# One transfer for all constants, seven frame buffers, and value tails with buffers of their own in an eight-core encoder step

## The chip, the cores and the metric

The kernel runs on 8 cores of one Trainium2 chip. Every core runs the same program on its own 1024 new frames of one long stream and on 2 of 16 short running streams. The metric is the device time in microseconds (us) of the slowest core. Lower is better.

## What is computed

A two-layer encoder with D = 2048. Layer 0 is sliding-window attention with a gate, layer 1 is a Conformer convolution module; each is followed by a layer norm of `alpha * x + mixer(x)`. The change touches layer 0 alone:

```
h = x @ w_in                                  # 2048 -> 2048 q, 512 k, 512 v, 2048 gate
q, k = partial_rope(q), partial_rope(k)       # first 16 of each head's 64 dims
p = sink_probs(q k^T / 8 over this chunk and the two before it)
y = ((p @ v) * silu(g)) @ w_out
return y, k[:, S - wc:], v[:, S - wc:]        # the newest keys and values are outputs too
```

## The kernel before, in words

Every engine has its own instruction stream, written out from one list of events (`EV`, made by `stage_a`). Semaphores tie the streams together. The events of the first 140 us are:

- `("x", p)` for frame tiles p = 0 to 9 (128 frames each): TensorE transposes the tile, 16 blocks of 128x128, into `psT` (L671), and ScalarE (even p, L852) or VectorE (odd p, L1077) copies it to `B1`. There is one `psT`, so tile p + 1 waits for the copy of tile p.
- `("tok", "k", i)`: a key tile. TensorE does 16 matmuls of 512 columns into `psA` (L621), ScalarE copies `psA` to `t32` (L864), VectorE rotates it in place (L1098 to L1104), GpSimd casts it to `t16` (L1314), and at a `flush` event TensorE transposes two such tiles into `psQ` (L697). The order is x0, k0, x1, x2, k1, x3, k2, x4, k3 and so on.
- `("tok", "v", i)`: a value tile; ScalarE copies it straight to `V` (L858). For the last two tiles VectorE also copies `psA` to `t32` in f32 (L1087), and SyncE stores that to `nv_p` and `nv_s`.
- `("tok", "q", j, i)`: 36 query tiles, between them the attention of earlier items. Then come gates, the output projection and layer 1.

Weights of the projection come in blocks of 512 columns, each in two halves (`load_wa(b, half)`, L1272) into one of three buffers `Wc`. The first 8 matmuls of a block wait for half 0, the other 8 for half 1. Weights and frames are both loaded by GpSimd (POOL), whose stream also holds the casts; constants, and all stores, are issued by SyncE (SP). `psA` has two buffers, so TensorE may start a tile only when the tile two before it has been copied out. `t32` has two buffers as well.

Three places matter here. Frame tiles have three buffers (`xb16`), so `load_xb(p + 3)` waits until tile p has been transposed. ScalarE begins with a wait for the nine constant transfers (`const_ld`, 144 = 9 x 16). And the keys' and the values' tails are stored from the same two `t32` buffers under one semaphore `kv_st`, so the copy of a query tile waits for all eight stores:

```
                    if kind == "q":
                        act.wait_ge(kv_st, 128)
                    act.activation(out=t32[r % 2][:], in_=psA[c % 2][:], func=AF.Copy).then_inc(proj_act, 1)
```

Of the kernel before, what the change touches and what calls it, by code (L numbers as in the profile page):

```python
# [11 lines left out]
NCORES = 8  # L12
ALPHA = float((2.0 * 2) ** 0.25)
# [7 lines left out]
GATE_BLOCKS = ((160, 368), (528, 368), (896, 368))  # L21

# [137 lines left out]
def build_nc():  # L160
# [14 lines left out]
    cosd = din("cosd", [128, 80])  # L175
    sind = din("sind", [128, 80])
    kmAd = din("kmA", [128, 24])
    kmBd = din("kmB", [128, 24])
    hvd = din("hv", [128, 1])
    sinkd = din("sinkl", [128, 16])  # L180
# [5 lines left out]
    bpolyd = din("bpoly", [128, 64])  # L186
    clgd = din("clg", [128, 16])
    clbd = din("clb", [128, 16])
# [36 lines left out]
    cosT, _ = sb("cosT", [128, 10, 8], F32)  # L225
    sinT, _ = sb("sinT", [128, 10, 8], F32)
    kmA, _ = sb("kmAs", [128, 24], F32)
    kmB, _ = sb("kmBs", [128, 24], F32)
    hv, _ = sb("hvs", [128, 1], F32)
    esk, _ = sb("esk", [128, 16], F32)  # L230
    epst, _ = sb("epst", [128, 1], F32)
    bpoly, _ = sb("bpolys", [128, 64], F32)
    clg, _ = sb("clgs", [128, 16], F32)
    clb, _ = sb("clbs", [128, 16], F32)
# [25 lines left out]
    assert p <= TOP  # L260
    p = px
# [141 lines left out]
    xb_ld = [sem("xb_ld%d" % i) for i in range(3)]  # L403
# [14 lines left out]
    kv_st, cache_st, ut_st = sem("kv_st"), sem("cache_st"), sem("ut_st")  # L418
# [56 lines left out]
    def sync_engine():  # L475
        sp.dma_start(out=ident32[:], in_=identd).then_inc(ident_ld, 16)
        for dst, src in ((cosT[:].rearrange("p a b -> p (a b)"), cosd),
                         (sinT[:].rearrange("p a b -> p (a b)"), sind), (kmA[:], kmAd), (kmB[:], kmBd),
                         (hv[:], hvd), (esk[:], sinkd), (bpoly[:], bpolyd), (clg[:], clgd), (clb[:], clbd)):
            sp.dma_start(out=dst, in_=src).then_inc(const_ld, 16)  # L480

        sp.wait_ge(rot_dve, 9)
        sp.dma_start(out=nk_p[0:64, :], in_=t32[0][64:128, :]).then_inc(kv_st, 16)
        sp.wait_ge(rot_dve, 10)
        sp.dma_start(out=nk_p[64:128, :], in_=t32[1][0:64, :]).then_inc(kv_st, 16)
        for b in range(2):
            sp.dma_start(out=nk_s[b, 112:128, :], in_=t32[1][64 + 32 * b:80 + 32 * b, :]).then_inc(kv_st, 16)
# [4 lines left out]
        sp.dma_start(out=nv_p[64:128, :], in_=t32[1][0:64, :]).then_inc(kv_st, 16)  # L492
        for b in range(2):
            sp.dma_start(out=nv_s[b, 112:128, :], in_=t32[1][64 + 32 * b:80 + 32 * b, :]).then_inc(kv_st, 16)
# [6 lines left out]
        sp.wait_ge(kv_st, 128)  # L501
# [96 lines left out]
        sp.wait_ge(kv_st, 128)  # L598
# [11 lines left out]
    def tensor_engine():  # L610
# [53 lines left out]
        for ev in EV:  # L664
            if ev[0] == "x":
                p = ev[1]
                pe.wait_ge(xb_ld[p % 3], 16 * (p // 3 + 1))
                if p >= 1:
                    pe.wait_ge(*((xT_act, p // 2 + 1) if p % 2 else (xT_dve, p // 2)))
                for kk in range(16):  # L670
                    ins = pe.transpose(out=psT[:, kk * 128:(kk + 1) * 128],  # L671
                                       in_=xb16[p % 3][:, kk * 128:(kk + 1) * 128], identity=identb[:])
# [169 lines left out]
    def scalar_engine():  # L842
        act.wait_ge(const_ld, 144)
# [4 lines left out]
        for ev in EV:  # L848
# [5 lines left out]
            elif ev[0] == "tok":  # L854
# [202 lines left out]
    def vector_engine():  # L1057
# [15 lines left out]
        for ev in EV:  # L1073
# [5 lines left out]
            elif ev[0] == "tok":  # L1079
                _, c, t, kind, j, i, r, _ = ev  # L1080
                dve.wait_ge(proj_act, t + 1)
                if kind == "v":

                    if i >= 8:
                        dve.wait_ge(q16_pool, 10)
                        dve.wait_ge(kv_st, 64)
                        dve.tensor_copy(out=t32[i - 8][:], in_=psA[c % 2][:]).then_inc(vtail_dve, 1)  # L1087
                    continue

                if r == 0:  # L1090
                    dve.wait_ge(const_ld, 144)
# [192 lines left out]
    def gpsimd_engine():  # L1284
        def load_xb(p):
            pool.dma_start(out=xb16[p % 3][:], in_=xcat[p * 128:(p + 1) * 128, :]).then_inc(xb_ld[p % 3], 16)
# [6 lines left out]
        load_wa(0, 0)  # L1293
# [253 lines left out]
```

## Time and profile before

| | us |
|---|---|
| median of 3 runs | 1189.37 (1188.51 to 1192.06) |
| the profiled execution, its own time | 1187.58 |
| its span, from the first to the last instruction of the slowest core (core 6) | 1186.5 |
| spans of cores 0, 3, 4, 6 | 1185.7, 1186.4, 1185.0, 1186.5 |
| spans of cores 1, 2, 5, 7 | 1170.8, 1171.5, 1167.3, 1169.6 |
| TensorE (PE) busy on core 6 | 1113.5 |

A span is counted from a core's own first instruction. Times in the rows below start there too. PE is TensorE's matmul stream, DVE VectorE, ACT ScalarE, POOL GpSimd, SP SyncE. In a timeline row the square bracket holds the idle time of that engine ahead of the row, and what ended it. The landing time of a transfer counts from the start of its issue.

### The profile page before, as it was taken

The numbers are of one execution on the slowest core, as the hardware profiler recorded it, in microseconds if no ns is written. First come the engines' busy times: TensorE is split into PE (matmuls) and PEld (weight loads), VectorE is DVE, ScalarE is ACT, GpSimd is POOL, SyncE is SP. The second block draws the span as 40 slices with busy tenths as digits, with TensorE's granted clock in tenths as the row PEclk, the third lists the DMA queues.
The fourth block names the chain that finished last, engine by engine and source line by source line (L and its number), as shares of the span: only waits on it lengthen the run. The fifth ranks groups of instructions, "written<-read, shape, count | busy, mean of one in ns | idle before, by whom it ended". The sixth has DMA issues, their size and how long they took to land.

```text
span 1186.5 us, 20776 instructions; the slowest of 8 cores (1167.3 to 1186.5 us)
## 1 busy us (share of the span) xinstructions
PE 1113.5 (94%) x7168; PEld 625.3 (53%) x7168; DVE 594.0 (50%) x1119; ACT 437.6 (37%) x918; POOL 348.8 (29%) x315
## 2 busy tenths in 40 slices
PE   2899799999999999999999999999999999669996
PEld 1454344444555564444556666666666666424442
DVE  1320367666888825777512322332222226379996
ACT  1211256665655411222312222222222223457773
POOL 1320111121333231000003334443333348126565
PEclk9999899999999999999999999999999999979998
DMA  9995640436940495343644986676555564962334
GB/s 131 132 165 77 116 70 4 72 45 100 142 74 6 67 244 103 142 147 137 145 74 81 133 151 107 107 124 116 95 96 94 98 109 99 175 206 96 113 116 155
DMA packets 104305, 132.40 MB, mean 112 GB/s; under 512 B 6574, under 2 KB 93230, under 8 KB 99150
## 3 DMA queue, kind: packets, MB, share of 16 engines
q0 software_dynamic: 66448, 69.54, 39.5%
q1 hardware_dynamic: 37756, 61.54, 16.7%
q8 instruction: 60, 0.98, 0.3%
q14 instruction: 41, 0.34, 0.1%
HBM read 172.03 MB, written 29.70 MB: 170 GB/s over the span
## 4 chain that ended last, share of the span: by engine, by line
PE 81%; DMA 6%; DVE 6%; issue 4%; ACT 2%; POOL 0%; SPq 0%; DVEq 0%; ACTq 0%; POOLq 0%
PE psA L621 26%; PE pC L733 10%; PE pa L750 10%; PE pg L750 10%; PE pb L750 10%; PE pc L762 5%; DMA xb<-xcat 4%; PE pE L837 2%; PE pS L639 2%; DMA cs<-cst 2%; PE pOD L657 1%; DVE x32e L1033 1%; DVE zt L1241 1%; ACT zt L985 1%; PE psQ L697 1%
## 5 line engine op out<-in xcount | busy, mean ns | idle before, releaser
L621 PE MATMUL psA<-W,B 128*128 128x512 bf16 x896 | 210.0, 389 | 16.4 <-ACT B L852 11.3
L621 PEld LDWEIGHTS psA<-W,B 128*128 128x128 bf16 x896 | 85.5, 100 | 122.9 <-issue 34.1
L1352 POOL TENSOR_TENSOR E<-cmask,wpolys 128x1152 bf16<-128x1152 bf16 x64 | 133.9, 2122 | 3.0 <-PE pc L762 2.6
L750 PE MATMUL pa<-x1T,cw 128*128 128x368 bf16 (+1 forms) x768 | 127.5, 319 | 0.3 <-issue 0.3
L750 PE MATMUL pb<-x1T,cw 128*128 128x368 bf16 (+1 forms) x768 | 125.8, 316 | 0.0
L621 PE MATMUL psA<-B,W 128*128 128x368 bf16 x768 | 125.8, 319 | 0.0
L750 PE MATMUL pg<-x1T,cw 128*128 128x368 bf16 (+1 forms) x768 | 125.5, 316 | 0.0
L837 PE MATMUL pE<-Wk,G 128*128 128x512 bf16 x448 | 99.5, 385 | 5.0 <-DVE x32e L1033 4.8
L750 PEld LDWEIGHTS pa<-x1T,cw 128*128 128x128 bf16 x768 | 75.2, 98 | 43.4 <-issue 0.4
L750 PEld LDWEIGHTS pb<-x1T,cw 128*128 128x128 bf16 x768 | 74.7, 97 | 42.4
L621 PEld LDWEIGHTS psA<-B,W 128*128 128x128 bf16 x768 | 72.3, 98 | 46.8 <-issue 6.1
L750 PEld LDWEIGHTS pg<-x1T,cw 128*128 128x128 bf16 x768 | 74.7, 97 | 41.5
L1143 DVE RECIPROCAL rD<-Dsb 128x256 f32<-128x256 f32 (+1 forms) x55 | 89.2, 1622 | 9.7 <-DVE Dsb L1132 9.6
L1179 DVE SCALAR_TENSOR_TENSOR S<-pc,bpolys,S 128x280 f32<-128x280 f32 x64 | 32.6, 509 | 115.2 <-ACT sq L945 114.7
L1314 POOL CAST t<-t 128x512 bf16<-128x512 f32 x46 | 28.3, 616 | 208.4 <-DVE t L1104 208.4
L930 ACT ACTIVATE sig<-pb 128x368 f32<-128x368 f32 (+1 forms) x48 | 22.7, 473 | 168.0 <-PE pb L750 167.9
L762 PE MATMUL pc<-Up,E 128*128 128x280 bf16 x576 | 79.1, 282 | 3.1 <-DVE S L1179 2.9
L1165 DVE SCALAR_TENSOR_TENSOR Ust<-sig,pa 128x368 bf16<-128x368 f32 x32 | 17.2, 537 | 121.9 <-ACT sig L930 121.9
L837 PEld LDWEIGHTS pE<-Wk,G 128*128 128x128 bf16 x448 | 44.0, 99 | 60.8 <-issue 10.3
L1181 DVE TENSOR_TENSOR S<-S,sq 128x280 f32<-128x280 f32 x64 | 73.6, 1150 | 0.0
L1320 POOL TENSOR_TENSOR B<-tg,B 128x368 bf16<-128x368 f32 x48 | 42.4, 883 | 102.5 <-DVE tg L1121 102.5
L882 ACT ACTIVATE P<-pS,kmBs 128x256 bf16<-128x256 f32 (+1 forms) x152 | 70.7, 465 | 0.0
(152 smaller groups left out, 1491.1 us busy)
## 6 DMA issues: line engine op xcount, KB each, us to landing
cw<-cwin POOLq DMA_DIRECT2D x16, 1536.0 KB, 13.7
W<-wina POOLq DMA_DIRECT2D x20, 1024.0 KB, 16.1
x32c<-xcat SPq DMA_DIRECT2D x9, 1024.0 KB, 5.7
x1s<-x32c SPq DMA_DIRECT2D x9, 1024.0 KB, 3.9
x32e<-x1s SPq DMA_DIRECT2D x8, 1024.0 KB, 5.4
y_p<-x32e SPq DMA_DIRECT2D x8, 1024.0 KB, 3.9
xb<-xcat POOLq DMA_DIRECT2D x10, 512.0 KB, 11.9
us<-Ust SPq DMA_DIRECT2D x64, 72.0 KB, 5.9
```

The source lines that it names most:

```text
L621: ins = pe.matmul(psA[c % 2][:, 0:cols], lhsT=lhsT(kk), rhs=rhs(kk), start=(kk == 0), stop=(kk == 15))
L733: ins = pe.matmul(pC[(g + 2) % 6][0:m, :], lhsT=B2[:, kk, c0:c0 + m], rhs=W[:, kk, :], start=(kk == 0), stop=(kk == 15))
L750: ins = pe.matmul(phases(p[it % 2], n), lhsT=cw[ct % 2][:, kk, col * 128:(col + 1) * 128], rhs=x1T[:, kk, :, t0:t0 + n], start=(kk == 0), ...
L762: ins = pe.matmul(pc[k % 2][:, 0:NC], lhsT=E4[k % NE][:, 4 * (8 - j):4 * (8 - j) + 4, :], rhs=Up[ct % 3][:, b, j:j + NC], start=(j == 0), ...
L837: ins = pe.matmul(pE[cg][0:m, :], lhsT=h_tile(kk), rhs=Wk[kk][:, cg * 512:(cg + 1) * 512], start=(kk == 0), stop=(kk == 15))
L882: act.activation(out=P2[k % 2][:, h * n4:(h + 1) * n4], in_=pS[u % 3][:, 256:256 + n4], func=AF.Exp, bias=kmB[:, bcol:bcol + 1], scale=0.1 ...
L1143: dve.reciprocal(out=rD[:, 0:n4], in_=Dsb[:, 0:n4]).then_inc(rcp_dve, 1)
L1179: dve.scalar_tensor_tensor(out=S1[:], in0=pc[k % 2][:, 0:NC], scalar=bpoly[:, k:k + 1], in1=S1[:], op0=OP.add, op1=OP.add).then_inc(s1_dve, 1)
L1181: dve.tensor_tensor(out=S2[:], in0=S2[:], in1=sq[k % 2][:], op=OP.add).then_inc(s2_dve, 1)
L1314: pool.tensor_copy(out=t16[r % 4][:], in_=t32[r % 2][:]).then_inc(q16_pool, 1)
L1320: pool.tensor_tensor(out=att, in0=tg[m % 2][:, 0:n], in1=att, op=OP.mult).then_inc(gated_pool, 1)
L1352: pool.tensor_tensor(out=E4[k % NE][:], in0=cmask[:].unsqueeze(1).broadcast_to([128, 36, 32]), in1=wpoly[:, k, :].unsqueeze(2).broadcast_t ...
```

## The change

All nine constant tensors become one DRAM tensor `consts` of 321 columns, loaded by one transfer of 128 rows of 1284 bytes. Frame tiles get seven buffers, four of them in memory that later holds a weight block (`W5c`), and the first seven loads are issued in one row, the second of them between the two halves of weight block 0. Weight blocks 1 and 2 are issued behind the last frame load, ahead of every cast. The values' tails go to two buffers `vt` of their own, and `kv_st` is split into `k_st` and `v_st`; a query tile's copy waits only for the key stores.

```diff
+NX = 7
+CONST_AT = tuple(itertools.accumulate((0, 80, 80, 24, 24, 1, 16, 64, 16, 16)))
...
+    xb16 += [sb("xb16_%d" % i, [128, 2048], BF, pc0 - 16384 + 4096 * (i - 3))[0] for i in range(3, NX)]
+    vt = [sb("vt%d" % i, [128, 512], F32, pc0 - 16384 + 2048 * i)[0] for i in range(2)]
...
         sp.dma_start(out=ident32[:], in_=identd).then_inc(ident_ld, 16)
-        for dst, src in ((cosT[:].rearrange("p a b -> p (a b)"), cosd),
-                         (sinT[:].rearrange("p a b -> p (a b)"), sind), (kmA[:], kmAd), (kmB[:], kmBd),
-                         (hv[:], hvd), (esk[:], sinkd), (bpoly[:], bpolyd), (clg[:], clgd), (clb[:], clbd)):
-            sp.dma_start(out=dst, in_=src).then_inc(const_ld, 16)
+        sp.dma_start(out=consts[:], in_=constd).then_inc(const_ld, 16)
...
         sp.wait_ge(vtail_dve, 1)
-        sp.dma_start(out=nv_p[0:64, :], in_=t32[0][64:128, :]).then_inc(kv_st, 16)
+        sp.dma_start(out=nv_p[0:64, :], in_=vt[0][64:128, :]).then_inc(v_st, 16)
...
     def scalar_engine():
-        act.wait_ge(const_ld, 144)
+        act.wait_ge(const_ld, 16)
...
                     if kind == "q":
-                        act.wait_ge(kv_st, 128)
+                        act.wait_ge(k_st, 64)
...
                     if i >= 8:
-                        dve.wait_ge(q16_pool, 10)
-                        dve.wait_ge(kv_st, 64)
-                        dve.tensor_copy(out=t32[i - 8][:], in_=psA[c % 2][:]).then_inc(vtail_dve, 1)
+                        dve.tensor_copy(out=vt[i - 8][:], in_=psA[c % 2][:]).then_inc(vtail_dve, 1)
...
         load_xb(0)
         load_wa(0, 0)
+        load_xb(1)
         load_wa(0, 1)
-        load_xb(1)
-        load_xb(2)
+        for p in range(2, NX):
+            load_xb(p)
+        for p in range(NX, 10):
+            pool.wait_ge(xT_pe, p - NX + 1)
+            load_xb(p)
+        for b in (1, 2):
+            load_wa(b, 0)
+            load_wa(b, 1)
         for ev in EV:
-            if ev[0] == "x":
-                p = ev[1]
-                if p + 3 < 10:
-                    pool.wait_ge(xT_pe, p + 1)
-                    load_xb(p + 3)
-                if p == 3:
-                    load_wa(1, 0)
-                if p == 6:
-                    load_wa(1, 1)
-                    load_wa(2, 0)
-                    load_wa(2, 1)
...
                 if b == 5:
+                    pool.wait_ge(v_st, 64)
+                    load_wo(3)
```

On GpSimd, at the start of the program, these rows stood behind the load of frame tile 0 (`xb_0`); `W_45`, `W_46` and `W_47` are weight buffers 0, 1 and 2, and a row of `W` is one half of a block unless it says x2:

```order
L1272 DMA W_45<-wina 128x8x512 x2
L1286 DMA xb_1_78<-xcat 128x2048
L1286 DMA xb_2_79<-xcat 128x2048
L1286 DMA xb_0_77<-xcat 128x2048 [waits xT_pe]
L1314 CAST t_0_71<-t_0_69 128x512 [waits rot_dve]
L1286 DMA xb_1_78<-xcat 128x2048 [waits xT_pe]
L1286 DMA xb_2_79<-xcat 128x2048 [waits xT_pe]
L1314 CAST t_1_72<-t_1_70 128x512 [waits rot_dve]
L1286 DMA xb_0_77<-xcat 128x2048 [waits xT_pe]
L1272 DMA W_46<-wina 128x8x512
```

At the same place of the changed kernel, on GpSimd, stand these:

```order
L1262 DMA W_45<-wina 128x8x512
L1276 DMA xb_1_70<-xcat 128x2048
L1262 DMA W_45<-wina 128x8x512
L1276 DMA xb_2_71<-xcat 128x2048
L1276 DMA xb_3_72<-xcat 128x2048
L1276 DMA xb_4_73<-xcat 128x2048
L1276 DMA xb_5_74<-xcat 128x2048
L1276 DMA xb_6_75<-xcat 128x2048
L1276 DMA xb_0_69<-xcat 128x2048 [waits xT_pe]
L1276 DMA xb_1_70<-xcat 128x2048 [waits xT_pe]
L1276 DMA xb_2_71<-xcat 128x2048 [waits xT_pe]
L1262 DMA W_46<-wina 128x8x512 x2
```

Both halves of `W_47` follow, and then the first cast. The load of tile 1 moved ahead of the second half of weight block 0, and four weight halves moved from behind later casts to ahead of the first one.

On VectorE, around the copies of the last two value tiles (`t_0_69` and `t_1_70` are `t32`), stood:

```order
L1115 COPY KT<-psQ 128x4x128 [waits proj_act,qT_pe]
L1115 COPY KT<-psQ 128x4x128
L1087 COPY t_0_69<-psA 128x512 [waits proj_act,q16_pool,kv_st]
L1115 COPY KTc<-psQ 128x4x128 [waits qT_pe]
L1115 COPY KTc<-psQ 128x4x128
L1087 COPY t_1_70<-psA 128x512 [waits proj_act,q16_pool,kv_st]
L1098 TENSOR_TENSOR rtmp<-t_0_69,cosT 128x64 [waits proj_act,rot_dve]
```

At the same place of VectorE's program stand now:

```order
L1105 COPY KT<-psQ 128x4x128 [waits proj_act,qT_pe]
L1105 COPY KT<-psQ 128x4x128
L1077 COPY vt_76<-psA 128x512 [waits proj_act]
L1105 COPY KTc<-psQ 128x4x128 [waits qT_pe]
L1105 COPY KTc<-psQ 128x4x128
L1077 COPY vt_77<-psA 128x512 [waits proj_act]
L1088 TENSOR_TENSOR rtmp<-t_0_61,consts_sb 128x64 [waits proj_act,rot_dve]
```

Nothing moved here; the two copies write other buffers and wait for less.

## Rows read from the trace of the kernel before

**Rows 1.** The page: busy time, and the chain that ended last, by engine.
```profile
PE 1113.5 (94%) x7168; PEld 625.3 (53%) x7168; DVE 594.0 (50%) x1119; ACT 437.6 (37%) x918; POOL 348.8 (29%) x315
PE 81%; DMA 6%; DVE 6%; issue 4%; ACT 2%; POOL 0%; SPq 0%; DVEq 0%; ACTq 0%; POOLq 0%
```

**Rows 2.** Timeline of PE on core 6, 0 to 60 us: start, length.
```profile
10.36 1.86 PE L671 MATMUL psT<-identb,xb 128*128 128x128 bf16 x16 [10.36 <-DMA xb<-xcat]
23.48 5.20 PE L621 MATMUL psA<-W,B 128*128 128x512 bf16 x16 [11.26 <-ACT B L852]
29.30 1.05 PE L671 MATMUL psT<-identb,xb 128*128 128x128 bf16 x16 [0.62 <-DMA xb<-xcat]
39.37 3.62 PE L621 MATMUL psA<-W,B 128*128 128x512 bf16 x16
```

**Rows 3.** Timeline of ACT on core 6, 19 to 67 us.
```profile
19.64 1.28 ACT L844 ACT_TABLE_LOAD   x1 [19.64 <-DMA clbs<-clb]
47.93 0.60 ACT L864 ACTIVATE t<-psA 128x512 f32<-128x512 f32 x1 [1.63 <-PE psA L621]
52.28 0.60 ACT L864 ACTIVATE t<-psA 128x512 f32<-128x512 f32 x1 [3.75 <-PE psA L621]
57.07 0.60 ACT L864 ACTIVATE t<-psA 128x512 f32<-128x512 f32 x1 [1.63 <-PE psA L621]
66.72 0.60 ACT L864 ACTIVATE t<-psA 128x512 f32<-128x512 f32 x1 [9.05 <-PE psA L621]
```

**Rows 4.** Weight loads issued by 4 us, and frame tiles 1 and 2: landing times.
```profile
L1272 POOL DMA_DIRECT2D W<-wina x2: 883/894/905, 2.3 to 3.2; - x2
DMA to landing us min/median/max: 17.8/20.4/23.0
...
L1286 POOL DMA_DIRECT2D xb<-xcat x2: 571/573/575, 4.1 to 4.6; - x2
DMA to landing us min/median/max: 25.0/26.3/27.6
```

**Rows 5.** DMA view of 10 to 15 us, then of 15 to 20 us.
```profile
DMA packets 1024, 0.57 MB, mean 114 GB/s; under 512 B 507, under 2 KB 1024, under 8 KB 1024
...
DMA packets 1036, 0.82 MB, mean 163 GB/s; under 512 B 255, under 2 KB 1036, under 8 KB 1036
```

**Rows 6.** PE on core 6, frame tile 7 and what follows it.
```profile
60.38 1.47 PE L671 MATMUL psT<-identb,xb 128*128 128x128 bf16 x16 [3.47 <-DMA xb<-xcat]
61.65 4.91 PE L621 MATMUL psA<-W,B 128*128 128x512 bf16 x16
```

**Rows 7.** ACT, then PE, on core 6 where the first query tiles begin.
```profile
111.23 0.60 ACT L858 ACTIVATE V<-psA 128x512 bf16<-128x512 f32 x1 [2.86 <-PE psA L621]
115.13 0.60 ACT L858 ACTIVATE V<-psA 128x512 bf16<-128x512 f32 x1 [3.30 <-PE psA L621]
126.36 1.08 ACT L864 ACTIVATE t<-psA 128x512 f32<-128x512 f32 x2 [10.64 <-DMA nv_s<-t]
133.59 0.60 ACT L864 ACTIVATE t<-psA 128x512 f32<-128x512 f32 x1 [6.14 <-PE psA L621]
127.10 6.28 PE L621 MATMUL psA<-W,B 128*128 128x512 bf16 x16 [5.17 <-ACT t L864]
```

**Rows 8.** POOL on core 6: the first and a later cast, then three weight halves.
```profile
30.78 0.61 POOL L1314 CAST t<-t 128x512 bf16<-128x512 f32 x1 [17.48 <-DVE t L1104]
50.34 0.62 POOL L1314 CAST t<-t 128x512 bf16<-128x512 f32 x1 [4.10 <-DVE t L1104]
55.42 2.67 POOL L1272 DMA_DIRECT2D W<-wina  x3
```

**Rows 9.** Waits of PE on core 5, 0 to 160 us: total, times, longest.
```profile
PE psA L621 <- ACT t L864: 2.8, 1, 2.8
```

**Rows 10.** Waits of PE from 1000 us on: core 6, then core 5.
```profile
PE pE L827 <- DMA Wk<-cwout: 5.7, 1, 5.7
...
PE pE L827 <- DMA Wk<-cwout: 10.1, 1, 10.1
```

More of the change, by code:

```diff
@@ L1 @@
+import itertools
 import numpy as np
@@ L21 @@
 GATE_BLOCKS = ((160, 368), (528, 368), (896, 368))
+CONST_AT = tuple(itertools.accumulate((0, 80, 80, 24, 24, 1, 16, 64, 16, 16)))
+NCONST = CONST_AT[-1]
 W_ORDER = (4, 5, 0, 1, 2, 3, 6, 7, 8, 9)
@@ L174, in build_nc @@
     cwout = din("cwout", [2048, 2048])
[L175 to L180, printed above, removed]
+    constd = din("consts", [128, NCONST])
     ckd = din("ck", [2, 128, 512])
@@ L224, in build_nc @@
     cmask, _ = sb("cmask", [128, 32], BF)
[L225 to L230, printed above, removed]
+    consts, _ = sb("consts_sb", [128, NCONST], F32)
+    cosT, sinT, kmA, kmB, hv, esk, bpoly, clg, clb = (consts[:, a:b] for a, b in zip(CONST_AT, CONST_AT[1:]))
+    cosT, sinT = (t.rearrange("p (a b) -> p a b", b=8) for t in (cosT, sinT))
     epst, _ = sb("epst", [128, 1], F32)
-    bpoly, _ = sb("bpolys", [128, 64], F32)
-    clg, _ = sb("clgs", [128, 16], F32)
-    clb, _ = sb("clbs", [128, 16], F32)
     base = top["at"]
@@ L402, in build_nc @@
         sem(x) for x in ("ident_ld", "const_ld", "lnc_ld", "lne_ld", "lnb_ld", "vc_ld", "st_ld", "wp_ld"))
-    xb_ld = [sem("xb_ld%d" % i) for i in range(3)]
+    xb_ld = [sem("xb_ld%d" % i) for i in range(NX)]
     wa_ld = [sem("wa_ld%d" % i) for i in range(3)]
@@ L500, in sync_engine @@
         sp.wait_ge(og_dve, NI)
-        sp.wait_ge(kv_st, 128)
+        sp.wait_ge(k_st, 64)
+        sp.wait_ge(v_st, 64)
         sp.dma_start(out=lnGc[:], in_=plgd[0]).then_inc(lnc_ld, 16)
@@ L597, in sync_engine @@
                 load_xe(n + 3)
-        sp.wait_ge(kv_st, 128)
+        sp.wait_ge(k_st, 64)
+        sp.wait_ge(v_st, 64)
         sp.wait_ge(cache_st, 96)
@@ L1293, in gpsimd_engine @@
         load_wa(0, 0)
+        load_xb(1)
         load_wa(0, 1)
-        load_xb(1)
-        load_xb(2)
-        for ev in EV:
-            if ev[0] == "x":
-                p = ev[1]
-                if p + 3 < 10:
-                    pool.wait_ge(xT_pe, p + 1)
-                    load_xb(p + 3)
-                if p == 3:
-                    load_wa(1, 0)
-                if p == 6:
-                    load_wa(1, 1)
-                    load_wa(2, 0)
-                    load_wa(2, 1)
-            elif ev[0] == "tok" and ev[3] != "v":
+        for p in range(2, NX):
[6 more added lines that the diff above has]
+            load_wa(b, 1)
+        for ev in EV:
+            if ev[0] == "tok" and ev[3] != "v":
                 _, c, t, kind, j, i, r, _ = ev
@@ L1332, in gpsimd_engine @@
                     load_wa(b + 3, 1)
-                if b in (4, 5):
-                    load_wo(b - 2)
+                if b == 4:
+                    load_wo(2)
+                if b == 5:
+                    pool.wait_ge(v_st, 64)
+                    load_wo(3)
                 if b in (7, 8):
```

28 lines of the change are left out of this document (12 added, 16 removed).

## The prediction

> **What bounds the kernel now.** I read the page first. TensorE is busy for 1113.5 us of a span of 1186.5, and it holds 81% of the chain that ended last [rows 1]. So a change that adds or removes no matmul can win only where TensorE stands still, and at most about 73 us. I looked next at the spans of the cores: cores 0, 3, 4 and 6 take about 1186 us, the other four 1167 to 1171. The metric is the slowest core, so what matters is what the change does on the slow four, and I work on core 6. The change edits the first 140 us. I read TensorE's timeline there, then ScalarE's, then the landing times of the transfers that they wait for. TensorE stands still at three places that the edits touch.
>
> The first is the start. TensorE transposes frame tile 0 at 10.36 us, then idles 11.26 us until its copy by ScalarE is done, and begins key tile 0 at 23.48 [rows 2]. ScalarE waited up to 19.64 for the last of nine constant transfers, and then loaded its table, before it could start that copy [rows 3]. The second is frame tile 7, at 60.38: the wait is 3.47 us for its transfer [rows 6]. The third is at 127.10: 5.17 us for ScalarE's copy of a query tile, which itself had waited 10.64 us for the store of a value tail [rows 7].
>
> **The third place, value tails.** The query copy now waits for the key stores alone, which are over since the key stage, and nothing else holds it. Value tiles follow each other in 3.46 us where no flush stands between them (2.86 of ScalarE's idle time and 0.60 of copy, at 111.23 [rows 7]). None stands ahead of the first three query tiles, so the third would be copied 3 x 3.46 = 10.4 us after the last value tile, at 125.5. It is copied at 133.59 [rows 7], 8.1 us later. TensorE's own rows say the same: 5.17 us of wait, and the 16 matmuls behind it take 6.28 us where a tile without a wait ahead takes 3.62 [rows 2, 7], together 7.8. The granted clock is behind the second part: after the wait TensorE runs for a while at 1.2 GHz instead of 2.4. I take **-8.0 us**. It falls short only if another wait takes the place. The next thing due is the cast of the second query tile, which the flush behind the third needs. From a tile's copy to the end of its cast it takes 3.0 us (47.93 to 50.96 [rows 3, 8]), so copied at 122.0 it is cast by 125.0, half a microsecond ahead of need. VectorE loses two waits and gains none. SyncE's stores still follow in the same order, and nobody waits for them now until the load into `W5c`, behind the last query block.
>
> **The second place, frame tiles.** With seven buffers, tiles 3 to 6 are issued before 9 us (each issue takes 0.57 us [rows 4]) and land in one row behind tile 2, one every 3.1 us (tile 1 at 4.1 + 25.0 = 29.1 us, tile 2 at 4.6 + 27.6 = 32.2 [rows 4]). Key tiles take 4.35 to 4.79 us each (47.93, 52.28, 57.07 [rows 3]). So frames outrun TensorE from there on. Tiles 7 to 9 wait for transposes 0 to 2 only. Tile 7 comes at about 46 us and no longer behind a half of weight block 1. The copy of key tile 6 came 9.65 us after that of tile 5 (66.72 - 57.07 [rows 3]) and would come 4.4 after: **-5.2 us**. It is made of the wait of 3.47, of the transposes and matmuls at the low clock (1.47 for 1.05, and 4.91 for 3.62 [rows 2, 6]), 1.7, together 5.2. The weights stay covered. Seven frames behind tile 2 end at about 52 us, a half block takes 6.1 (26.2 - 20.1 [rows 4]), so block 1 lands at about 58 and 65 and block 2 at 71 and 77. Block 1 is needed at about 77 (66.72 less 3.1, and three more key tiles), block 2 some 35 us later.
>
> GpSimd pays for this. Between the third transpose (about 35 us) and its first cast it issues one frame and four weight halves, 0.57 + 4 x 0.89 = 4.1 us [rows 4, 8]. The first cast stood at 30.78 [rows 8] and moves to about 40. Its result is needed for ScalarE's copy of key tile 2 and for the first flush, both at about 45 (47.93 less one tile, and 2.1 us later by the start below). The second cast would be due at 42 anyway. Cover remains, so I take nothing; without the cover it would cost 4 us once.
>
> **The first place, the start.** Here the edits work against each other. The constants now come as one transfer of 128 x 1284 bytes, 0.164 MB, instead of nine. ScalarE would be free well before 12.2 us, when transpose 0 ends, and tile 0's copy would be done near 14.5. But key tile 0 also needs weight block 0. Its first half landed at 2.3 + 17.8 = 20.1 us and its second at 3.2 + 23.0 = 26.2 [rows 4], while tile 0 ran from 23.48 for 5.20 us to 28.7 [rows 2]. So in the kernel before the constants hid the weights, with 2.5 us to spare on the second half. In the changed kernel frame tile 1 stands ahead of that second half, and that costs what tile 1 cost before: 29.1 - 26.2 = 2.9 us. What the constants give back: in 10 to 15 us, with 507 of 1024 packets under 512 bytes, the rate was 114 GB/s, against 163 in the next 5 us with 255 of them [rows 5]. That is 0.25 MB, 1.5 us, lost in this stretch. The stretch ahead lost some too, and the new transfer takes 0.164 MB / 163 GB/s = 1.0 us of it. I take 1.5 us, between 0 and 3 (twice the stretch). The second half then lands at 26.2 + 2.9 - 1.5 = 27.6. TensorE has done the first 8 matmuls by 22 or 23 and waits again, so it will be at the low clock: half of 6.28 is 3.1 us [rows 7]. Key tile 0 ends at 30.8 instead of 28.7: **+2.1 us**. At the high clock (half of 3.62) it would be +0.7. With no gain from the constants, and the transposes of tile 1 at the low clock as well (1.86 for 1.05 [rows 2]), it would be +4.4. With 3 us from the constants and the high clock it would be -0.8. Behind it the chain is the old one: rotation and copy of tile 1, transposes of tile 2 (landed by 31), key tile 1 at the low clock as before.
>
> The Trainium skill, "DMA: Bandwidth & Descriptors", section "Rules for kernel authors", says to coalesce many small transfers into one large one, since under 64 KB one pays mostly overhead. The trace agrees so far: nine small transfers, issued one behind the other, kept ScalarE until 19.64 us. At the fixed cost of about 2.0 us for a transfer that the page gives in "Anatomy of one DMA", eight fewer would take 16 us off that wait, which is an estimate from the page. The sum would stay as it is, since the weights' second half ends last there.
>
> **The sum.** -8.0 - 5.2 + 2.1 = -11.1 us on core 6. Its own execution took 1187.58 us, its span and 1.1 more; that makes 1176.5. The median of the runs is 1189.37, 1.8 above the profiled one. From it the forecast is **1178.3 us**. Cores 1, 2, 5 and 7 have little to win: core 5 waits only 2.8 us at the third place [rows 9]. They stay at 1168 to 1173 and don't become the slowest.
>
> **The rivals.**
> - The start wins. If the constants cost the DMA engines far more than the rows say, key tile 0 starts at the landing of the first half, at most 3.4 us earlier (23.48 - 20.1 [rows 2, 4]), and the second half isn't late. Then -8.0 - 5.2 - 3.4 = -16.6, 1172.8. Against it: the weights' own bytes at 163 GB/s fill that time. Chance 0.12.
> - The gain is partly given back at the end. The spans of the slow cores are about 15 us longer, so the cores reach the last stage at different times. There core 5 waits 10.1 us for `cwout`, core 6 only 5.7 [rows 10]. If the cores come level, their loads meet, and the longer wait could fall on the slow ones too: up to 10.1 - 5.7 = 4.4 us, 1182.7. For it: it is a wait of TensorE for transfers on both kinds of core. Chance 0.18.
> - The third stall returns as another wait, such as the cast or the weights of block 2, which now land later. Then only -5.2 + 2.1 is left: 1186.3, within 0.3%. Chance 0.07.
> - Slower: GpSimd is held. If its queue took no more transfers than were ever in flight before, the four weight halves issued at 35 us would hold GpSimd until earlier ones have landed, and with it every cast. ScalarE's copy of key tile 2 waits for the first cast, and TensorE can fill the other `psA` buffer but not start key tile 4, due at about 51 us. Were the first cast held until the second half of block 1 lands at 65, tile 4 would start at about 66: 15 us lost, net +4, 1193. It decides from the point where the first cast comes later than about 61 us. Against it: three halves in a row took 2.67 us [rows 8], 0.89 each, no more than the 0.89 of the first two (894 ns in the middle [rows 4]), with others in flight. Chance 0.05.
>
> The forecast keeps 0.58, with a range of its own from 1175 (a start of -0.8) to 1181 (+4.4). Over 0.3% (3.6 us, about what a measurement can tell from no change) faster are the forecast and the first two rivals: 0.88. Same 0.07, slower 0.05. The range reaches to the first rival and past the second: 1172.5 to 1184.5.
>
> **What would show it.** Right: TensorE's wait for ScalarE at 127 us and its wait for frame tile 7 are gone; ScalarE's table load starts before 12 us; key tile 0 pauses between its matmuls 8 and 9 for a half of `W`, and ends near 31; the first cast comes near 40 and nobody waits for it; the third query tile is copied 10.4 us after the last value tile; slow cores' spans near 1176. Wrong: key tile 0 ends before 28 us; a new wait for GpSimd or for weights between 40 and 120 us; core 6's last stage longer by more than 2 us; slow cores that keep their distance to the others for a reason other than these stalls.

## The result, and the profile after

The changed kernel takes 1180.3 us (median of 4 runs, 1178.53 to 1180.84). The kernel before takes 1188.94 us with the run on the same chip added. The ratio is 0.9923, with a 95% interval from 0.9898 to 0.9948. That is 9.1 us less, between 6 and 12. The forecast was 1178.3 us, 11.1 us less. With either kernel some executions run in a slower state, in which part of the cores show a lower granted clock; ratios, and gains in us, are from the others alone, while a median is of all.

The page of the changed kernel shows TensorE's work as before, with a shorter span around it. These are the same two lines as in [rows 1]; the missing matmuls are missing records.

```profile
PE 1104.4 (94%) x7112; PEld 624.3 (53%) x7168; DVE 594.1 (50%) x1119; ACT 437.4 (37%) x918; POOL 348.6 (30%) x315
PE 83%; DVE 6%; issue 4%; DMA 4%; ACT 1%; DVEq 0%; POOL 0%; SPq 0%; ACTq 0%; POOLq 0%
```

The view of the cores is the first surprise: span, then TensorE's mean granted clock.

```profile
core 0: 1175.2 us, clock 0.983
core 1: 1176.9 us, clock 0.983
core 2: 1176.6 us, clock 0.983
core 3: 1170.9 us, clock 0.983
core 4: 1177.5 us, clock 0.982
core 5: 1175.0 us, clock 0.982
core 6: 1175.0 us, clock 0.984
core 7: 1171.1 us, clock 0.988
```

Before there were four cores at about 1186 us and four at about 1169. Now all lie between 1171 and 1177.5. The slow four gained 8 to 15 us (cores 0, 3, 4, 6: 10.5, 15.5, 7.5, 11.5). Cores 1, 2 and 5 lost 5 to 8 us (core 5 went from 1167.3 to 1175.0). Which cores are slow changes from one execution to the next (the last section has the rows), so the two groups say more here than one core compared with itself.

The start of TensorE on core 6 answers to [rows 2]. Columns: start, length, and in brackets the idle time ahead and what ended it.

```profile
9.73 1.86 PE L663 MATMUL psT<-identb,xb 128*128 128x128 bf16 x16 [9.73 <-DMA xb<-xcat]
16.75 3.57 PE L613 MATMUL psA<-W,B 128*128 128x512 bf16 x8 [5.16 <-DMA W<-wina]
26.40 3.57 PE L613 MATMUL psA<-W,B 128*128 128x512 bf16 x8 [6.08 <-DMA W<-wina]
33.21 1.05 PE L663 MATMUL psT<-identb,xb 128*128 128x128 bf16 x16 [1.75 <-DVE B L1069]
34.10 3.62 PE L613 MATMUL psA<-W,B 128*128 128x512 bf16 x16
```

Key tile 0 is cut in two: each half waits for its half of weight block 0. ScalarE answers to [rows 3] and [rows 7]:

```profile
4.63 1.28 ACT L836 ACT_TABLE_LOAD   x1 [4.63 <-DMA consts_sb<-consts]
56.15 0.60 ACT L856 ACTIVATE t<-psA 128x512 f32<-128x512 f32 x1 [1.63 <-PE psA L613]
60.50 0.60 ACT L856 ACTIVATE t<-psA 128x512 f32<-128x512 f32 x1 [3.75 <-PE psA L613]
...
108.91 0.60 ACT L850 ACTIVATE V<-psA 128x512 bf16<-128x512 f32 x1 [3.30 <-PE psA L613]
119.38 0.60 ACT L856 ACTIVATE t<-psA 128x512 f32<-128x512 f32 x1 [2.86 <-PE psA L613]
```

The constants are there at 4.63 us instead of 19.64. The copies of key tiles 5 and 6 are 4.35 us apart, where it was 9.65. The third query tile is copied 10.47 us after the last value tile, where it was 18.46. GpSimd answers to [rows 8]:

```profile
35.33 3.53 POOL L1262 DMA_DIRECT2D W<-wina  x4
38.83 0.66 POOL L1300 CAST t<-t 128x512 bf16<-128x512 f32 x1
```

The four weight halves went out in 3.53 us, and the first cast stood at 38.83. From 30 to 120 us no wait for GpSimd shows on TensorE, ScalarE or VectorE of any core.

The last stage has the second surprise. These rows come from the tile view of `pE`, the last stage's output, first core 6 before and then core 4 after (each the slowest). They hold the stage's first output tile; the times are those of its first and last matmul's start.

```profile
L827 PE MATMUL pE<-Wk,G x64: 376/379/634, 1026.8 to 1055.2; 128*128 128x512 bf16 x64
```

```profile
L819 PE MATMUL pE<-Wk,G x62: 379/379/634, 1013.4 to 1049.9; 128*128 128x512 bf16 x62
```

I call the time from the first matmul of `pE` to the end of the span the last stage. Before, it took 159.7 us on core 6 (1186.5 - 1026.8) and 153.7 on core 5. After, it takes 164.1 us on core 4 (1177.5 - 1013.4) and 160.9 on core 6. So at its beginning the slowest cores were 12 to 13 us ahead of before (1013.4 against 1026.8 or 1025.3), and at the end 9. The waits of TensorE there, on core 4 after, answer to [rows 10]:

```profile
PE pE L819 <- POOL G L1393: 12.3, 2, 8.5
PE pE L819 <- DMA Wk<-cwout: 9.9, 1, 9.9
PE pE L829 <- DVE x32e L1025: 2.7, 4, 1.7
```

Both waits are now long on one core, the one of 9.9 us for `cwout` and the one for GpSimd, which stands behind the return of the convolution's results from DRAM (`Cn`, read from `cs`).

But what sets the length of this stage is on VectorE. Its timeline shows when it gets the results, and when it adds the first output tile to the residual (`x32e`), which frees the banks that the second output tile needs. First core 6 before, then core 4 after:

```profile
1036.99 0.69 DVE L1241 TENSOR_TENSOR zt<-Cn,pR 128x512 f32<-128x512 bf16 x1 [10.44 <-DMA Cn<-cs]
1059.09 0.68 DVE L1033 SCALAR_TENSOR_TENSOR x32e<-x32e,pE 128x512 f32<-128x512 f32 x1
```

```profile
1027.70 0.69 DVE L1231 TENSOR_TENSOR zt<-Cn,pR 128x512 f32<-128x512 bf16 x1 [14.94 <-DMA Cn<-cs]
1049.81 0.68 DVE L1025 SCALAR_TENSOR_TENSOR x32e<-x32e,pE 128x512 f32<-128x512 f32 x1
```

From the results to the first of these adds VectorE takes 22.1 us in both, without a pause for a load. TensorE's second output tile begins 0.9 us behind it, and the span ends 126.5 to 126.8 us later. These three times are the same (22.1, 0.9 to 1.1, 126.3 to 126.9) on all 72 cores of the nine profiles in which `cwout` is loaded whole and in its old place. So the last stage lasts about 149.5 us and the time from its start until the results are back: 10.2 us on core 6 before, 4.2 on core 5, 14.3 on core 4 after. TensorE's wait for `cwout` inside it ends in the shadow of VectorE's work and adds nothing, though on core 4 after by only 0.2 us: core 5 before waited 10.1 us for it [rows 10] and had the shortest last stage.

### The profile page after: what moved, and what is told of

It reads as the page before. It is cut to its first block, busy times and chain, and to the rows that moved or that the text cites. A ratio compares the mean times of both kernels' runs of the same rounds, so it can differ in the third digit from the quotient of the medians.

```text
span 1177.5 us, 20707 instructions; the slowest of 8 cores (1170.9 to 1177.5 us)
## 1 busy us (share of the span) xinstructions
PE 1104.4 (94%) x7112; PEld 624.3 (53%) x7168; DVE 594.1 (50%) x1119; ACT 437.4 (37%) x918; POOL 348.6 (30%) x315
## 4 chain that ended last, share of the span: by engine, by line
PE 83%; DVE 6%; issue 4%; DMA 4%; ACT 1%; DVEq 0%; POOL 0%; SPq 0%; ACTq 0%; POOLq 0%
PE psA L613 27%; PE pC L725 10%; PE pa L742 10%; PE pb L742 10%; PE pg L742 10%; PE pc L754 5%; PE pE L829 2%; PE pS L631 2%; DMA cs<-cst 2%; DMA W<-wina 2%; PE pOD L649 2%; DVE x32e L1025 2%; DVE zt L1231 1%; PE psQ L689 1%; DVE x32e L1035 1%
## 5 line engine op out<-in xcount | busy, mean ns | idle before, releaser
L613 PE MATMUL psA<-W,B 128*128 128x512 bf16 x866 | 203.2, 386 | 13.3 <-DMA W<-wina 10.5
L829 PE MATMUL pE<-Wk,G 128*128 128x512 bf16 x438 | 97.0, 379 | 3.4 <-DVE x32e L1025 2.7
L1169 DVE SCALAR_TENSOR_TENSOR S<-pc,consts_sb,S 128x280 f32<-128x280 f32 x64 | 32.5, 509 | 114.5 <-ACT sq L937 114.1
L874 ACT ACTIVATE P<-pS,consts_sb 128x256 bf16<-128x256 f32 (+1 forms) x152 | 70.6, 464 | 0.0
```

The costliest lines, as they stand in the source:

```text
L613: ins = pe.matmul(psA[c % 2][:, 0:cols], lhsT=lhsT(kk), rhs=rhs(kk), start=(kk == 0), stop=(kk == 15))
L829: ins = pe.matmul(pE[cg][0:m, :], lhsT=h_tile(kk), rhs=Wk[kk][:, cg * 512:(cg + 1) * 512], start=(kk == 0), stop=(kk == 15))
L874: act.activation(out=P2[k % 2][:, h * n4:(h + 1) * n4], in_=pS[u % 3][:, 256:256 + n4], func=AF.Exp, bias=kmB[:, bcol:bcol + 1], scale=0.1 ...
L1169: dve.scalar_tensor_tensor(out=S1[:], in0=pc[k % 2][:, 0:NC], scalar=bpoly[:, k:k + 1], in1=S1[:], op0=OP.add, op1=OP.add).then_inc(s1_dve, 1)
```

## The experiments

The theory after the result: the three edits act as worked out, each at its place; frame tile 1 ahead of the weights costs 2.9 us; and the last stage gives back 2 to 4 us because the cores now arrive there level and share bandwidth. The rivals: the wait for the constants was on the path, and the give-back has nothing to do with the last stage's transfers. All ratios are to the kernel before, run on the same chip in the same rounds. "Trailing" and "leading" name the slow and the fast core of neighbours 0 and 1, 2 and 3, 4 and 5, 6 and 7.

### One edit at a time

**The constants alone.** Edit: `consts` in one transfer, nothing else of the change.

```diff
-        for dst, src in ((cosT[:].rearrange("p a b -> p (a b)"), cosd),
...
-            sp.dma_start(out=dst, in_=src).then_inc(const_ld, 16)
+        sp.dma_start(out=consts[:], in_=constd).then_inc(const_ld, 16)
```

> The kernel before with the constants in one transfer, nothing else. Theory: the constants' wait is not what sets the start; what they give back is time of the DMA engines. In the changed kernel the second half of weight block 0 landed at about 26 us on core 6 with a frame tile ahead of it, where 29.1 was due, so one transfer saves about 2.5 us of transfers. Tile 2 then lands near 29.7 instead of 32.2, key tile 1 starts 2.5 us earlier, and the time falls by 1.5 to 2.5 us, 1186.5 to 1187.5 against 1188.9. Rival: the wait for the constants was on the path; key tile 0 starts and ends 3.4 us earlier and the time falls by 3.4 us or more. The two other stalls (frame tile 7, value tails) stay in either case.

Measured: 1184.6 us against 1186.96, ratio 0.9979 (0.997 to 0.9988), 2.5 us less. TensorE on core 6:

```profile
16.92 3.46 PE L608 MATMUL psA<-W,B 128*128 128x512 bf16 x8 [5.59 <-DMA W<-wina]
23.44 3.50 PE L608 MATMUL psA<-W,B 128*128 128x512 bf16 x8 [3.06 <-DMA W<-wina]
31.70 4.65 PE L608 MATMUL psA<-W,B 128*128 128x512 bf16 x16
```

The second half of the block now lands at 23.4 instead of 26.2: 2.8 us. Key tile 0 begins 6.6 us earlier than before but ends only 1.8 us earlier (26.9 against 28.7), and key tile 1 begins 1.6 us earlier (31.70 against 33.34). The wait for the constants was not the path; the weights behind it were. The theory holds, and the 2.5 us are at the upper end of what it gave. The stall at the value tails stayed: ScalarE waited 10.45 us for `nv_s` on this core.

**The frame buffers alone.** Edit: `NX = 7` and the new order of loads on GpSimd.

> The kernel before with the seven frame buffers and the new order of loads, nothing else. Theory: the second half of weight block 0 lands at about 29 us, key tile 0 ends at about 32.5 instead of 28.7 (+3.8), the stall at frame tile 7 goes (-5.2 on cores 0, 3, 4, 6), the stall at the value tails stays. Net -1.5 us, 1187.5. Rival: more frames in flight are a gain from the start on and the time falls by 5 us. Second rival: casts behind the four weight halves hold the key tiles; then a wait for GpSimd shows near 45 us and the time is not below that of before.

Measured: 1186.97 us against 1186.96, ratio 0.9998 (0.9988 to 1.0008). Nothing is won; the theory had 1.5 us, outside this interval. On its slowest core (core 1):

```profile
36.28 4.49 PE L623 MATMUL psA<-W,B 128*128 128x512 bf16 x16
```

```profile
111.97 0.60 ACT L860 ACTIVATE V<-psA 128x512 bf16<-128x512 f32 x1 [3.30 <-PE psA L623]
131.16 0.60 ACT L866 ACTIVATE t<-psA 128x512 f32<-128x512 f32 x1 [6.24 <-PE psA L623]
```

Key tile 1 begins 2.9 us later than on core 6 before, and the mean of all eight cores moves by as much (its copy from 37.1 to 40.0 us). Key tile 6 then comes without a stall, so the last value tile is copied at 111.97, some 3 us earlier than the 115.13 of [rows 7]. But the third query tile is copied 19.2 us behind it, where [rows 7] had 18.5, and by the last stage, which begins at 1024.2 on this core, 2 us are left. The last stage took 162.1 us there. So on this core the frames' gain is paid for once at the start and then thinned out by the value tails' stall and the last stage. Averaged over the eight cores nothing is left even before that: the last value tile is copied at 111.1 us on average, and was at 111.2. There was no wait for GpSimd.

**The value tails alone.** Edit: `vt`, and `kv_st` split in two.

> The kernel before with the value tails stored from buffers of their own, nothing else. Theory: third query tile 10.4 us after the last value tile on every core, instead of 18 to 19 on the slow cores and 13 to 15 on the fast ones; slow cores reach the last stage 8.0 us earlier, fast ones 2 to 4. If the last stage costs more when cores arrive level, some of it is given back: slow cores still trail by 3 to 5 us, so at most 1 to 2 us. 1181 to 1183. Rival without give-back: 1180.9 flat, with last stages of 148.5 us on slow and 143 on fast cores as before.

Measured: 1181.18 us against 1186.96, ratio 0.9953 (0.994 to 0.9965), 5.6 us less. The third query tile comes 10.47 us behind the last value tile on core 6:

```profile
114.94 0.60 ACT L861 ACTIVATE V<-psA 128x512 bf16<-128x512 f32 x1 [3.30 <-PE psA L624]
125.41 0.60 ACT L867 ACTIVATE t<-psA 128x512 f32<-128x512 f32 x1 [2.86 <-PE psA L624]
```

The spacing is 10.4 to 10.5 us on every core. The slowest core (core 0) took 161.4 us in the last stage. (The 148.5 and 143 us of the expectation are not on the measure used here, by which it was 159.7 and 153.7 before.) Of the 8.0 us that every slow core gains at this place 5.6 are left in the time, 2.4 less than all of it, where the theory allowed for 1 to 2 given back. This is the largest of the three edits. The three ratios alone add up to 8.3 us less; together they give 9.1.

### The start

**Weights first.** Edit of the changed kernel:

```diff
         load_xb(0)
         load_wa(0, 0)
-        load_xb(1)
         load_wa(0, 1)
-        for p in range(2, NX):
+        for p in range(1, NX):
             load_xb(p)
```

> The changed kernel with both halves of weight block 0 ahead of frame tile 1. Theory: the second half lands 2.9 us earlier, key tile 0 ends near 26.5 instead of 29.5 us, key tile 1 starts 2 to 3.5 us earlier, and all cores gain this; 2.5 us off if nothing is given back, 1177.8. Rival: the first frames then come late, key tile 1 waits for tile 2, which lands at the same time as in the changed kernel (near 29 us), and only 0 to 1.5 us are left. Second rival: the last stage eats it, because it depends on how the cores meet there.

Measured: 1175.12 us against 1186.96, ratio 0.9897 (0.9883 to 0.991), 12.2 us less. That is 3.1 us better than the changed kernel by the ratios. On core 6:

```profile
23.59 3.50 PE L613 MATMUL psA<-W,B 128*128 128x512 bf16 x8 [3.67 <-DMA W<-wina]
31.86 4.64 PE L613 MATMUL psA<-W,B 128*128 128x512 bf16 x16
```

The second half came at 23.59 instead of 26.40: 2.8 us, where the prediction had named 2.9 as the price of the new order. Key tile 1 began 2.2 us earlier on core 6, but took 4.64 us instead of 3.62, so that its copy came only 1.2 us earlier there; on average over the eight cores it came 3.3 us earlier (34.95 against 38.23). The last stage on core 6 began at 1010.6 instead of 1014.1, and 1.7 us of that are the low clock at 126 us (last section), which core 6 escaped in this run. The rival of late frames fell. The intervals of the two kernels overlap (0.9883 to 0.991 and 0.9898 to 0.9948), so the 3.1 us rest on these rows more than on the times.

**Frame tile 1 transposed early.** Edit of the changed kernel's event list; its order of loads stays.

```diff
     ev.append(("x", 0))
+    ev.append(("x", 1))
     for i in range(10):
-        if i == 1:
-            ev.append(("x", 1))
```

> The changed kernel with its order of loads, but frame tile 1 transposed ahead of key tile 0, in the time in which TensorE waits for the weights. Theory: what the changed kernel pays at the start is the second half of weight block 0 standing behind frame tile 1, and everything between that landing and key tile 1. Key tile 0 ends as now, near 29.5 us, but key tile 1 then starts 1 to 1.5 us behind it instead of 4.5, near 31: 3 us off, ratio to the kernel before 0.989 to 0.990, as with the weights first. Rival: the first half of key tile 0 now starts later, behind tile 1, and key tile 0 ends 1 to 2 us later, so at most 1.5 us are left.

Measured: 1174.97 us against 1186.56, ratio 0.9902 (0.9885 to 0.9918), 2.5 us better than the changed kernel by the ratios. On core 6:

```profile
19.79 1.87 PE L662 MATMUL psT<-identb,xb 128*128 128x128 bf16 x16 [8.21 <-DMA xb<-xcat]
21.45 3.36 PE L612 MATMUL psA<-W,B 128*128 128x512 bf16 x8
26.04 1.89 PE L612 MATMUL psA<-W,B 128*128 128x512 bf16 x8 [1.24 <-DMA W<-wina]
29.72 3.62 PE L612 MATMUL psA<-W,B 128*128 128x512 bf16 x16
```

TensorE works in the gap. It waits only 1.24 us for the second half and keeps its high clock: the last 8 matmuls of key tile 0 take 1.89 us instead of 3.57. Key tile 1 begins at 29.72 instead of 34.10. On average over the eight cores its copy comes 4.9 us earlier than in the changed kernel (33.38 against 38.23), and of this 2.5 are left in the time; the last stage is longer on the slowest cores (163.1 us on core 2, 164.2 on core 6). Here too the interval overlaps that of the changed kernel. Both experiments say the same of the start: it was bound by the weights and by what stood around them.

### The last stage

**A quarter of the columns.** To see whether the give-back comes from the loads of `cwout`, two kernels load only the first quarter of the columns of its last eight blocks, and multiply by that quarter four times. Three quarters of these weights are left out.

```diff
-        load_cout(2, Wk9[:, 0:3, :], 8, 11)
-        load_cout(3, Wk9[:, 3:6, :], 11, 14)
+        load_cout(2, Wk9[:, 0:3, 0:512], 8, 11, 512)
+        load_cout(3, Wk9[:, 3:6, 0:512], 11, 14, 512)
...
-        load_cout(4, Wk9[:, 6:8, :], 14, 16)
+        load_cout(4, Wk9[:, 6:8, 0:512], 14, 16, 512)
```

> The kernel before, which loads only the first quarter of the columns of the last eight blocks of cwout (its products take this quarter four times), so three quarters of these weights are left out. With e8 it tells whether the gain is lost to these loads. Theory: the last stage gets shorter on all cores, by 8 us or more, and the slow cores and the fast ones need the same time in it to within 1.5 us. Rival: the last stage's length depends on something else than these loads; then it keeps its 160 and 155 us.

> The changed kernel with the same quarter of the columns, three quarters of these weights left out. Theory: without the loads there is nothing to lose when the cores arrive level, so the slowest core is 12 to 13 us faster than that of e7, as far as it is ahead when the last stage begins (1026.8 against 1014.6). Rival: the 2 to 4 us are lost again; the distance to e7 is 9 us, as with all columns.

> The changed kernel with a quarter of the columns of the last eight blocks of cwout again (three quarters of these weights left out), for a time with an interval. Theory: the ratio to the kernel before is 0.981 to 0.982, that is 12 us below the kernel before with the same quarter (0.9917). Rival: 0.984, 9 us below it.

Measured on the kernel before: 1176.2 us, ratio 0.9917 (0.9904 to 0.9931). The first set of runs of the changed kernel gave no ratio; its profiled execution took 1165.04 us. The second gave 1164.85 us, ratio 0.9821 (0.9807 to 0.9836), as the theory had it, and the rival's 0.984 lies outside. The tile view of `pE`, first cores 4 and 5 of the kernel before, then core 1 of the changed one, with spans of 1176.0, 1165.6 and 1164.6 us:

```profile
L827 PE MATMUL pE<-Wk,G x62: 379/379/634, 1026.7 to 1041.8; 128*128 128x512 bf16 x62
...
L827 PE MATMUL pE<-Wk,G x64: 377/379/634, 1016.1 to 1031.4; 128*128 128x512 bf16 x64
```

```profile
L819 PE MATMUL pE<-Wk,G x64: 376/379/634, 1015.0 to 1030.3; 128*128 128x512 bf16 x64
```

The last stage takes 149.3, 149.5 and 149.6 us. On all eight cores of the kernel before it is 149.0 to 149.6, whether trailing or leading. In the changed kernel's two profiles it is 149.1 to 151.0. With all columns it was 153.7 to 161.0 before and 158.2 to 164.1 after. So the difference between trailing and leading cores in this stage, and the loss when they are level, both go with the bytes of `cwout`. They act through the results: with a quarter of the columns VectorE no longer waits for them on 22 of these 24 cores, and for 1.7 us at most on the other two, so that about 149.5 us remain. The distance between the two kernels becomes 11.4 us by the medians' ratios (0.9917 - 0.9821) instead of 9.1. The intervals of the times alone would not tell these apart; the length of the stage on 24 cores does.

What a level arrival does can be read from the other profiles without a further run. In eight pairs of neighbours that arrive within 2.7 us of each other (the changed kernel and the one with weights first), the later core needs 160.0 to 164.1 us in the last stage, 162.1 on average. In the 16 pairs that arrive 5 to 12 us apart (before, and each edit alone), it needs 158.0 to 162.1, 159.7 on average. The earlier core needs 153.0 to 158.5 when it is that far ahead, and 158.2 to 162.1 when it is not. So with a level arrival the later core needs 2.3 us more and the earlier one about 4; in the four pairs of the kernel with tile 1 transposed early, which is told above, the later core needs 162.1 to 164.2. These are comparisons of kernels that differ in more than the distance, and no run set the distance alone, so that it is the distance that costs is likely but not shown. The Trainium skill, "HBM Reference", section "Specifications (TRN2)", says that the two cores of a domain share its bandwidth. The rows fit that, though no run here names which cores share, or tells the neighbour's transfers from those of the other six cores.

**Order in the last stage.** Two edits try to win this back, in three runs. In the first, the load of three blocks of `cwout` is issued behind the return of the results, on top of weights first:

```diff
-        load_cout(3, Wk9[:, 3:6, :], 11, 14)
...
         gate_out(0, (0, 1))
         for i in range(2):
             pool.wait_ge(c_ld[i], 512)
+        load_cout(3, Wk9[:, 3:6, :], 11, 14)
```

> The kernel with the weights first, and in the last stage the load of three blocks of cwout issued behind the return of the convolution's results from DRAM instead of ahead of it. Theory: in the last stage the results' way through DRAM waits behind 3 MB of cwout; with 1.5 MB less ahead they return about 8 us earlier (near 1012 instead of 1020), the last block lands earlier too, and the last stage shrinks by 3 to 5 us: ratio to the kernel before 0.986. Rival: the sum of bytes decides, the wait for the results turns into a wait for cwout of the same length, and the time stays at the 0.990 of the kernel with the weights first.

Measured: 1175.6 us, ratio 0.9911 (0.9898 to 0.9923), not better than 0.9897. TensorE on core 6:

```profile
1039.75 4.78 PE L819 MATMUL pE<-Wk,G 128*128 128x512 bf16 x12 [18.41 <-DMA Wk<-cwout]
```

The results did return early (GpSimd's wait for them ended at 1014.94 on this core). But the wait became one of 18.41 us for `cwout`, and now this one is on the path: VectorE stands idle for 10.61 us until the first output tile is there. The rival was right.

In the second, the loads of the norm's gain and of two residual tiles are held until the last block of `cwout` has landed, once on top of weights first and once on top of the early transpose:

```diff
-        sp.dma_start(out=lnGe[:], in_=plgd[1]).then_inc(lne_ld, 16)
-        sp.wait_ge(sum_pe, 5)
-        load_xe(1)
...
+        sp.wait_ge(sum_pe, 5)
+        sp.wait_ge(co_ld[4], 16)
+        sp.dma_start(out=lnGe[:], in_=plgd[1]).then_inc(lne_ld, 16)
+        load_xe(1)
         load_xe(2)
```

> The kernel with the weights first, and in the last stage the loads of the layer norm's gain and of the second and third residual tile (3 MB) held until the last block of cwout has landed. Theory: what the last stage loses when the cores arrive level is a share of bandwidth, and TensorE's wait of 7.8 us for the last block of cwout is set by the bytes beside it. With 3 MB taken out of its way it lands 4 to 6 us earlier and the last stage is 4 to 6 us shorter: ratio to the kernel before 0.985. Rival: the held loads are late for the first tiles' residual and norm, and VectorE's wait for them takes back what was won; the ratio stays at 0.990 or worse.

> The changed kernel with frame tile 1 transposed early, and the same three loads of the last stage held until the last block of cwout has landed. Theory: as for the kernel with the weights first, 4 to 6 us below the same kernel without the hold, ratio to the kernel before 0.985 to 0.986. Rival: no gain, 0.990.

Measured: 1174.91 us, ratio 0.9899 (0.9882 to 0.9916), and 1172.86 us, ratio 0.9887 (0.9871 to 0.9904). The waits of TensorE on core 4 of the first, from 1000 us on, and VectorE's timeline there:

```profile
PE pE L829 <- DVE x32e L1025: 9.3, 2, 8.7
...
PE pE L819 <- DMA Wk<-cwout: 2.4, 1, 2.4
```

```profile
1025.33 0.69 DVE L1231 TENSOR_TENSOR zt<-Cn,pR 128x512 f32<-128x512 bf16 x1 [14.16 <-DMA Cn<-cs]
1047.43 0.68 DVE L1025 SCALAR_TENSOR_TENSOR x32e<-x32e,pE 128x512 f32<-128x512 f32 x1
```

The wait for `cwout` shrank to 2.4 us, and one of 8.7 for VectorE stood in its place. VectorE did not wait for the held loads, as the rival had it: its rows from 1025.33 to 1047.43 show no wait for a load, and take the same 22.1 us as without the hold. `cwout` now landed earlier than needed, because TensorE's wait for it had been hidden behind VectorE's work all along (on core 6 of the kernel with the weights first, TensorE had done the first output tile and still waited 1.0 us for VectorE's add). The results themselves did not come back sooner: 11.1 us after the start of the stage on average over the eight cores, against 10.9 without the hold. So the ratio of 0.985 to 0.986 was missed by both, and the theory fell at the step that took the wait for `cwout` as the one that sets the stage. The last kernel has the lowest time of all that load every weight, 13.4 us below the kernel before, and its interval hardly meets that of the changed kernel. Against the same kernel without the hold (0.9902) it can't be told apart.

## Why the prediction came out as it did

The mechanism was right at the value tails and at the frame tiles. At the start its order of events was right and its size was not. The sum was 2 us too hopeful, which is less than the interval of 6 to 12 us can tell. It holds one step that was mis-sized and lacks one that was missed and one that was listed as a rival and came in part.

- **Value tails, -8.0.** Measured -8.0 on core 6 (18.46 to 10.47 us). The cast of the second query tile was in time. Right.
- **Frame tiles, -5.2.** Measured 9.65 to 4.35 us, -5.3, and the same on all eight cores after. GpSimd's weight halves cost nothing, and the first cast at 38.83 was where it was put (about 40). Right.
- **The start, +2.1.** The step was mis-sized. Its first term, 2.9 us for tile 1 ahead of the weights, stands: with weights first the second half lands 2.8 us earlier. Its second term, 1.5 us back from the constants, measured 2.8 us (26.2 to 23.4 with the constants alone). So key tile 0 ended 1.3 us later (copied at 30.07 against 28.77), not 2.1. (Nor did the second half have 2.5 us to spare before: that is its distance to the end of key tile 0, which has eight matmuls in it, and on cores 3 and 4 TensorE waited 0.2 to 0.3 us for it.) And "key tile 1 at the low clock as before" was wrong on four cores: on core 6 it took 3.62 us instead of the 5.30 it took before. The copy of key tile 1 came at 37.82 instead of 38.74, so on core 6 the start gave 0.9 us instead of taking 2.1. That was core 6's good fortune: on the eight cores this copy moved by -0.9 to +3.7 us, and by +1.2 on average.
- **A stretch that the sum did not have.** On cores 2, 4 and 6 the query tile at 126 us ran at the low clock, and took 1.7 us more than before. This is told below.
- **The last stage.** "Partly given back at the end", with a chance of 0.18 and a price of up to 4.4 us, did happen. The last stage of the slowest core went from 159.7 to 164.1 us. For one and the same core 6 it was 1.2 us (159.7 to 160.9). That the 4.4 us agree with the price is luck. The price was read from TensorE's waits for `cwout` (10.1 less 5.7 us), and these do not set the stage; the results do, which came back 10.2 us after its start on core 6 before and 14.3 on core 4 after. The forecast should have carried a part of it in the sum, since the edits were to bring the two groups of cores level.
- **The fast cores.** "They stay at 1168 to 1173 and don't become the slowest" was wrong. Core 5 went from 1167.3 to 1175.0, and core 1 is the second slowest. Core 5 reached the last stage 0.7 us earlier than before and took 8.4 us more in it (153.7 to 162.1). The forecast had priced the level arrival for the trailing cores and not for the leading ones.

Summed for core 6: -0.9 at key tile 1, -5.3 at the frames, -8.0 at the tails, +1.7 at the low clock make -12.5; its last stage began 12.7 us earlier (1026.8 to 1014.1) and took 1.2 more, -11.5. That this is near the -11.1 of the forecast is luck in part: 3.0 us at the start that were better than forecast stand against 2.9 that the sum did not have. The metric follows the slowest core, and that is now core 4, 9.0 us under core 6 before. Of the rule on coalescing in the Trainium skill, which the prediction cites, the runs show the effect on the wait (19.64 to 4.63 us, 15.0 where the estimate from the page was 16), and 2.5 us of the time. The section with the fixed cost gives it for transfers issued by GpSimd, and these nine were issued by SyncE.

What stays open: why, in the kernels with the tails' stall, the third query tile is copied 17 to 20 us behind the last value tile on the trailing core of each pair and 13 to 15 on the leading one. The transfers of the neighbour may be the cause; no run took them away in that stretch. Open too is whose transfers delay the results in the last stage when all cores arrive level.

## What to carry to other kernels

Load first what is consumed first: when a wait is taken away, see which transfer landed just in its shadow, because this is what binds next, and don't put anything in front of it. An edit that brings trailing cores level with leading ones is judged on all cores, since the leading ones can lose what the others gain. And before a wait is attacked, see what is due right behind it: TensorE's wait for `cwout` was one of the two long ones in the last stage, and taking 5 us off it gave nothing, because VectorE was not ready. The interval that fits the stage's length on every core, here the return of the results, is the one to shorten.

## What the runs showed of the hardware

- In each profile of a kernel that kept the tails' stall or lacked one of the edits, one core of each pair of neighbours reached the last stage 5 to 12 us behind the other, and which one changed from run to run: cores 0, 3, 4, 6 before, cores 1, 2, 4, 6 with the constants alone, cores 1, 2, 4, 7 with the frames alone. It is not a property of the core.
- Nine small transfers cost the weights beside them 2.8 us. In 10 to 15 us the DMA engines of core 6 moved 157 GB/s in the changed kernel with 2 packets under 512 bytes, against 114 with 507 before [rows 5].

```profile
DMA packets 763, 0.79 MB, mean 157 GB/s; under 512 B 2, under 2 KB 761, under 8 KB 763
```

- The granted clock fell after waits of 1.14 and 0.57 us on some cores and not on others. First core 6 of the changed kernel, then its core 7, around the first scores (the last row of core 6 ends with the window, one matmul short of the tile's 16):

```profile
124.75 0.38 PE L631 MATMUL pS<-B,KT 64*128 64x256 bf16 x2 [1.14 <-ACT P L874]
125.70 0.31 PE L649 MATMUL pOD<-P,V 128*64 128x256 bf16 x2 [0.57 <-ACT P L874]
126.27 5.10 PE L613 MATMUL psA<-W,B 128*128 128x512 bf16 x15
```

```profile
124.75 0.31 PE L649 MATMUL pOD<-P,V 128*64 128x256 bf16 x2 [0.57 <-ACT P L874]
125.32 3.63 PE L613 MATMUL psA<-W,B 128*128 128x512 bf16 x16
```

The same waits are there on both, and one core goes on at 1.2 GHz for a while and the other at 2.4 (granted clock 0.54 on core 6 from 126.4 to 130 us, 1.00 on core 7 from 125.4 to 128.8). In the profiles of the four kernels that keep the tails' stall, 32 cores, none lost anything here; in the nine profiles without the stall 18 of 72 cores did, up to 1.7 us each. So the loss was seen only where the stall was gone, there on a core in four, and 1.7 us of it can hide or fake a part of a small gain.
